# The cache copies of a decoder step: from the queue of loads to ScalarE's own queue

## The chip, the cores and the metric

One core of a Trainium2 chip runs the whole program. The metric is device time in microseconds of one execution; the median of three runs before the change is 1448.44 us (1447.27 to 1450.13).

## The reference

One inference step of a one-layer decoder trunk, all in fp32, for one prompt of 256 tokens and 8 samples of 4 new tokens each (288 tokens of width 1024 together):

```
h = rmsnorm(x);  [q | k | v | u] = h @ w_in
A: 8 heads x 64, dilated window attention ((128,1), (512,4), (2048,16)) with a relative bias;
   samples attend to cache_k_win, cache_v_win (8 x 2048 x 512 each) and their own new rows
B: causal pooling over 2/4/8/16 positions, a small product, a scale
x += [A | B] @ w_out
x += cross-attention (4 heads x 256) to 256 memory tokens (samples: cache_mem_k, cache_mem_v)
x += top-4-of-32 mixture of experts, gate-up 1024 x 2048 and down 1024 x 1024 each
y = rmsnorm(x)
```

It also returns the samples' caches moved on by four rows: `k_win_sample[b] = concat(cache_k_win[b], k_new)[4:]`, and likewise for v. The rows that stay are 2044 x 512 floats for each of 8 samples and two caches: 16 blocks of 4.19 MB that are moved from HBM to HBM and touched by no engine. These are the copies that this document is about.

## The kernel before

Five programs, one for each engine (`@block.sync`, `gpsimd`, `scalar`, `vector`, `tensor`), are written out by hand in a fixed order and meet through semaphores. PE's products go through seven PSUM banks in the order of the list `jobs`; `take` (L339) waits until a bank has been read, `product` (L346) until it is full, `read_out` (L352) until it has been emptied.

The stages are: squares and norms of x; `w_in` (eight 1 MB chunks in the buffer `wide`, one k-slice each) times the tokens, with bias products ("toep") between the first four chunks of each prompt tile; pooling; a loop over eight units, in which unit b of the prompt's attention (scores, exponentials, values) runs beside sample b's window attention; `w_out`; cross-attention with `w_xq`, `cache_mem_k`, `cache_mem_v`, `w_xo`; routing; then 32 experts, for each of which `wide` (8.4 MB of gate-up in four loads) and `slim` (4.2 MB of down in two loads) are filled once more.

SP issues all loads, in one hardware queue that is worked in order. `slim` also holds, in turn, w_xk, w_xv, w_out, w_xq and w_xo (`slim_round`, L476). `window` (L501) loads a sample's keys or values as two 1 MB loads. In front of a load SP waits for the semaphore that says that its buffer is free.

The 32 copies (`pieces`, L434; half a block each, 2.09 MB) are issued by SP too: `copy(n)` (L471) issues the next n of them, and the list `COPIES` (L267) says how many at each point: 7 around the bias load, 2 behind the first windows, one in most samples' turns, 1, 2, 5, 2 and 2 through the out projection and cross-attention, and 6 between the two halves of expert 0's weights (L586). They stand in the queue of loads, each behind the loads that were issued ahead of it. POOL issues the stores of small results in a queue of its own, with descriptors written by software. ScalarE (ACT) issues no DMA. It squares, takes exponentials and empties PSUM banks; `root` (L722), `unit_exp` (L767), `unit_out` (L779), `keys_in` (L858) and the loop over `XUNITS` (L873) are its parts that the change touches. Nothing in the program waits for copies except SP at its end (L615).

Of the kernel before, what the change touches and what calls it, by code (L numbers as in the profile page):

```python
# [94 lines left out]
def build(nc, i, o):  # L95
# [5 lines left out]
    with ctx:  # L101
# [164 lines left out]

        COPIES = [7, 2, 1, 1, 1, 1, 1, 1, 2, 5, 2, 2, 6]  # L267
        ROUND_AT = {3: 1, 7: 2}
# [139 lines left out]
        stored = {n: sem(f"stored_{n}") for n in ("copies", "kv", "pool", "mk", "mv", "y")}  # L408
# [25 lines left out]
        pieces = []  # L434
# [19 lines left out]
        def _(sp):  # L454
# [15 lines left out]

            def copy(n):  # L471
                for _ in range(n):
                    dst, src = pieces.pop(0)
                    sp.dma_start(dst, src).then_inc(stored["copies"], 16)

            def slim_round(r):  # L476
# [13 lines left out]
            load(sp, "mem", hn[:, 0:2, :], i["mem_prompt"][0].rearrange("(t p) d -> p t d", p=P))  # L490
            copy(3)

            sp.wait_ge(toep_out, 32)
            skew = bass.AP(toep_dram.tensor, P - 1, [[HEADS * TOEP - 1, P], [TOEP, HEADS], [1, SEQ]])
            load(sp, "toep", bias, skew)
            copy(COPIES.pop(0) - 3)

# [13 lines left out]
            window(kwin[1], i["cache_k_win"], 1, k_in[1])  # L511
            copy(COPIES.pop(0))
            for b in range(1, DEC_B):
                if b + 1 < DEC_B:
                    sp.wait_ge(scored, b)
                    window(kwin[(b + 1) % 2], i["cache_k_win"], b + 1, k_in[(b + 1) % 2])
                if b in ROUND_AT:
                    slim_round(ROUND_AT[b])
                else:
                    copy(COPIES.pop(0))  # L520

                bb, use = place(("pv", b - 1))
                sp.wait_ge(bank_full[bb], use + 1)
                window(vwin, i["cache_v_win"], b, v_in)
            copy(COPIES.pop(0))

# [5 lines left out]
            for b in range(4):  # L532
                cache_mem(cmem[b], "cache_mem_k", b, ck_in[b])
            copy(COPIES.pop(0))
            slim_round(3)
# [7 lines left out]
            for b in range(4, DEC_B):  # L543
                bb, use = place(("trck", b - 4, 1, 1))
                sp.wait_ge(bank_full[bb], use + 1)
                cache_mem(cmem[b - 4], "cache_mem_k", b, ck_in[b - 4])
                if b == 5:
                    copy(COPIES.pop(0))
            for b in range(4, DEC_B):
# [3 lines left out]
            slim_round(4)  # L553
            copy(COPIES.pop(0))
            read_out(sp, "xpt", 3)
# [5 lines left out]
            load(sp, "wr", wr, i["w_router"][0].rearrange("(p k) n -> p k n", k=KC))  # L561
            copy(COPIES.pop(0))
            b, use = place(("pvxt", 1))
# [17 lines left out]
            def step0():  # L581

                sp.wait_ge(wide_used, 8)
                for c in range(4):
                    sp.dma_start(wide[:, 2 * c:2 * c + 2, :], gate_up(0, c)).then_inc(wide_in[2 * c], 16)
                copy(COPIES.pop(0))  # L586
                for h in range(2):
                    sp.wait_ge(slim_used, 4 * h + 4)
                    sp.dma_start(slim[:, 4 * h:4 * h + 4, :], down(0, h)).then_inc(slim_in[4 * h], 16)
# [9 lines left out]
            step0()  # L599
            copy(len(pieces))  # L600
            with sp.Fori(1, EXPERTS) as e:
# [111 lines left out]
        def _(act):  # L713
# [8 lines left out]
            def root(col, n, src, junk, wait_eps=False):  # L722

                link(A(junk, src, ACT.Square, accum_out=meansq[0:n, col:col + 1]))
                A(stat[0:n, col:col + 1], meansq[0:n, col:col + 1], ACT.Sqrt, bias=eps[0:n, :], scale=1.0 / D).then_inc(squares, 1)

            act.wait_ge(consts, 2)
            for t, (t0, n) in enumerate(TOK):
                act.wait_ge(loaded[f"x{t}"], 16)
                root(t, n, x[0:n, t, :], hn[0:n, t, :])  # L730

            for t in range(2):
                for h in range(4 * t, 4 * t + 4):
                    ps, s = product(act, "toep", h)
                    A(toep_sb[h // 5][:, h % 5, :], ps[:, 0:TOEP], ACT.Copy).then_inc(s, 1)
                for c in range(3):
                    ps, s = product(act, "qkv", t, c)
                    A(qkvn[:, c, t, :], ps[:, :], ACT.Copy, scale=HD ** -0.5 if c == 0 else 1.0).then_inc(s, 1)  # L738
# [85 lines left out]
            def late_values(b):  # L824
                act.wait_ge(v_in, 32 * (b + 1))
                late_rows(vwin, late_v)

            unit_exp(0)
            late_keys(0)
            for b in range(DEC_B):  # L830
                unit_pt(b)
                if b >= 2:
                    sample_out(b - 2)
                if b:
                    sample_exp(b - 1)
                    late_values(b - 1)
                for f in FILL[b, 0]:
                    fill(f)
                unit_out(b)
                if b + 1 < DEC_B:  # L840
                    unit_exp(b + 1)
                    late_keys(b + 1)
                for f in FILL[b, 1]:
                    fill(f)
# [6 lines left out]
            for t, (t0, n) in enumerate(TOK):  # L851
                if t == 1:
                    sample_out(DEC_B - 1)
                for part in ([("out", t, 0), ("out", t, 1)] if t < 2 else [("out", 2)]):
                    read_out(act, *part)
                root(5 + t, n, x[0:n, t, :], hn[0:n, t, :])

            def keys_in(b):  # L858
                for m in range(2):
                    ps, s = product(act, "trck", b, m, 0)  # L860
                    A(ktm[b % 2][:, 0:4, P * m:P * m + P], ps[:, :].rearrange("p (c n) -> p c n", n=P), ACT.Copy).then_inc(s, 1)

            act.wait_ge(stored["kv"], 64)
# [8 lines left out]
            A(px, sx_bank[:, 0:NMEM], ACT.Exp, bias=stat[:, 40:41], accum_out=stat[:, 41:42]).then_inc(xexp, 1)  # L872
            for u, (hp, qt) in enumerate(XUNITS):  # L873
                act.wait_ge(summed, 17 + u)
                ps, _ = product(act, "xs", u)
                for h in range(2):
                    ins = A(lg[u % 2][:, h, :], ps[:, 256 * h:256 * h + 256], ACT.Exp, bias=stat[:, 8 + 4 * (u % 2) + h:9 + 4 * (u % 2) + h],
                            accum_out=stat[:, 10 + 4 * (u % 2) + h:11 + 4 * (u % 2) + h])
                    if h == 0:
                        ins.then_inc(expd, 1)  # L880
                    else:
                        b_, _ = place(("xs", u))
                        ins.then_inc(bank_free[b_], 1)
                ps, s = product(act, "xpt", u)
                A(pT[u % 2].rearrange("p c n -> p (c n)"), ps[:, :], ACT.Copy).then_inc(s, 1)
                ps, s = product(act, "xo_", u)
                A(ta[:, 4 * hp:4 * hp + 4, P * qt:P * qt + P], ps[:, :].rearrange("p (c n) -> p c n", n=P), ACT.Copy).then_inc(s, 1)

            ps, s = product(act, "xpts")
            for m in range(2):  # L890
# [1009 lines left out]
```

## Time and profile before

| | |
|---|---|
| median of three runs | 1448.44 us |
| profiled execution, and its span | 1451.07 us, 1449.3 us |
| PE busy, DVE busy, ACT busy | 88%, 33%, 16% |
| DMA traffic | 562.83 MB, mean 388 GB/s |
| hardware queue of SP | 557.16 MB, 94.1% of 16 engines |
| software queue of POOL | 5.13 MB, 0.9% |
| copies: 16 of keys, 16 of values | 2044 KB each, issued by SP |

The busy shares are means over stages with different limits, so they don't say what bounds the kernel. The page's row of GB/s by slices of the span does say that there are two parts: in the first 15 of 40 slices (some 540 us) the rate changes between 252 and 395 GB/s, and from then on it is steady between 426 and 430. A DMA instruction's own time on SP is that of its issue, not of its transfer; "us to landing" runs from the issue until the bytes are there.

### The profile page before, as it was taken

What the parts mean: (1) busy time and instruction counts of PE and PEld (TensorE: products, weight loads), DVE (VectorE), ACT (ScalarE), POOL (GpSimd) and SP (SyncE); (2) the same over time, 40 slices, a digit from 0 to 9 for tenths busy, and PEclk for the clock granted to TensorE, in tenths of its full rate; (3) what the DMA queues carried; (4) which work ended last, traced back from release to release, by engine and by line L of the source; (5) the groups of instructions that cost most, each with busy time, mean ns of one, the idle gap of its engine ahead of it and who ended that gap; (6) DMA issues with size and microseconds to landing.
All of it is one profiled execution on the core that took longest, in us unless ns stands there. A gap on an engine that the chain in (4) does not pass through costs nothing.

```text
span 1449.3 us, 16480 instructions
## 1 busy us (share of the span) xinstructions
PE 1274.4 (88%) x6397; PEld 530.7 (37%) x6397; DVE 479.3 (33%) x1020; ACT 238.5 (16%) x467; POOL 67.2 (5%) x69
## 2 busy tenths in 40 slices
PE   7985978899779799999999899899998999989996
PEld 4352333347554433333333333333332333333332
DVE  2038989631413523122221231213212222123124
ACT  2135343220221111100010011011010001001102
POOL 1010000002202400000000000000000000000000
PEclk9985988799999699999999999999999999999999
DMA  9979698799989999999999999999999999999993
GB/s 352 360 257 365 252 384 349 290 352 377 339 311 391 336 395 430 427 428 426 427 429 430 429 427 429 430 428 428 428 428 430 428 427 428 430 429 427 428 428 141
DMA packets 51212, 562.83 MB, mean 388 GB/s; under 512 B 6501, under 2 KB 8645, under 8 KB 20349
## 3 DMA queue, kind: packets, MB, share of 16 engines
q1 hardware_dynamic: 49589, 557.16, 94.1%
q0 software_dynamic: 1584, 5.13, 0.9%
q8 instruction: 26, 0.43, 0.1%
q14 instruction: 13, 0.11, 0.0%
HBM read 556.15 MB, written 73.28 MB: 434 GB/s over the span
## 4 chain that ended last, share of the span: by engine, by line
DMA 49%; PE 38%; DVE 10%; issue 1%; ACT 1%; SPq 0%; DVEq 0%
DMA wide<-in_w_gate_up 48%; PE bank L1816 11%; PE bank L1511 3%; PE bank L1400 3%; PE bank L1532 3%; PE bank L1845 2%; PE bank L1554 2%; PE bank L1618 2%; DVE small L1120 2%; DVE wide L1117 1%; PE bank L1416 1%; DMA wide<-in_cache_mem_k 1%; PE bank L1669 1%; DVE wide L1118 1%; PE bank L1798 1%
## 5 line engine op out<-in xcount | busy, mean ns | idle before, releaser
L1816 PE MATMUL bank<-wide,att 128*64 128x512 f32 x2048 | 463.7, 596 | 60.5 <-DMA wide<-in_w_gate_up 60.3
L1816 PEld LDWEIGHTS bank<-wide,att 128*64 128x64 f32 x2048 | 139.1, 136 | 365.1 <-issue 228.0
L1845 PE MATMUL bank<-slim,att 128*64 128x512 f32 x1024 | 226.8, 595 | 0.0
L1322 DVE TENSOR_SCALAR att<-bank 128x512 f32<-128x512 f32 x32 | 22.1, 691 | 471.4 <-PE bank L1816 471.4
L1845 PEld LDWEIGHTS bank<-slim,att 128*64 128x64 f32 x1024 | 70.6, 137 | 152.2 <-issue 149.2
L1301 DVE TENSOR_TENSOR x<-x,bank 128x512 f32<-128x512 f32 x68 | 46.6, 685 | 233.0 <-PE bank L1798 226.4
L920 ACT ACTIVATE att<-att 128x512 f32<-128x512 f32 x32 | 20.2, 630 | 520.0 <-DVE att L1322 520.0
L1798 PE MATMUL bank<-tb,att 128*128 128x512 f32 (+1 forms) x192 | 84.7, 611 | 1.8 <-issue 1.3
L929 ACT ACTIVATE tb<-bank 64x512 f32<-64x512 f32 x64 | 37.8, 591 | 234.1 <-PE bank L1845 233.7
L1532 PE MATMUL bank<-slim,ta 128*128 128x512 f32 x128 | 58.2, 608 | 0.0
L1120 DVE TENSOR_REDUCE small<-wide 128x24 f32<-128x1536 f32 x32 | 56.1, 1753 | 1.1
L1765 PE MATMUL bank<-att,mkT 128*128 128x128 bf16 x408 | 46.7, 224 | 1.4 <-DVE att L1252 1.4
L1554 PE MATMUL bank<-wide,pr 128*32 128x512 f32 x192 | 35.1, 886 | 12.9 <-DVE pr L1095 12.9
L1765 PE MATMUL bank<-att,ta 128*128 128x128 bf16 x408 | 46.2, 223 | 0.0
L1400 PE MATMUL bank<-wide,ta 128*128 128x512 f32 x96 | 43.8, 603 | 0.8 <-ACT att L738 0.8
L817 ACT ACTIVATE wide<-wide 32x512 f32<-32x512 f32 x64 | 40.1, 626 | 6.1 <-DMA wide<-in_cache_v_win 5.1
L1117 DVE TENSOR_TENSOR wide<-wide,bank 128x1024 f32<-128x1024 f32 x32 | 38.8, 1211 | 2.2 <-ACT wide L817 2.0
L1532 PEld LDWEIGHTS bank<-slim,ta 128*128 128x128 f32 x128 | 24.2, 194 | 33.2 <-issue 33.2
L1765 PEld LDWEIGHTS bank<-att,mkT 128*128 128x128 bf16 x408 | 28.6, 100 | 15.2 <-issue 14.6
L1329 DVE TENSOR_TENSOR att<-att 128x512 f32<-128x512 f32 x32 | 33.4, 1045 | 1.1
L1618 PE MATMUL bank<-ta,slim 128*128 128x288 f32 x128 | 31.3, 407 | 0.7 <-DVE ta L986 0.7
L925 ACT ACTIVATE att<-bank 128x512 f32<-128x512 f32 x32 | 19.1, 597 | 74.9 <-PE bank L1836 74.9
(271 smaller groups left out, 1131.8 us busy)
## 6 DMA issues: line engine op xcount, KB each, us to landing
wide<-in_w_gate_up SPq DMA_DIRECT2D x128, 2048.0 KB, 25.5
slim<-in_w_down SPq DMA_DIRECT2D x64, 2048.0 KB, 22.0
out_k_win_sample<-in_cache_k_win SPq DMA_DIRECT2D x16, 2044.0 KB, 24.3
out_v_win_sample<-in_cache_v_win SPq DMA_DIRECT2D x16, 2044.0 KB, 29.0
wide<-in_cache_k_win SPq DMA_DIRECT2D x16, 1024.0 KB, 9.6
wide<-in_cache_v_win SPq DMA_DIRECT2D x16, 1024.0 KB, 6.8
wide<-in_w_in SPq DMA_DIRECT2D x8, 1024.0 KB, 14.8
wide<-in_cache_mem_k SPq DMA_DIRECT2D x8, 1024.0 KB, 19.7
```

Of the source, the lines that this page charges most:

```text
L1117: V.tensor_tensor(prod[:, 0:2, :], pair, ps[:, :].unsqueeze(1).broadcast_to([P, 2, AW]), ALU.mult)
L1120: link(V.tensor_reduce(S_[b % 2][:, :, t, :], prod.rearrange("p k (h d) -> p k h d", d=HD), AX.X, ALU.add))
L1301: ins = V.tensor_tensor(dst, dst, bk[:, :], ALU.add)
L1400: ins = M(tk[c][0][:, :], ta[:, k, P * t:P * t + P], wide[:, k, 512 * c:512 * c + 512], start=k == 0, stop=k == KC - 1)
L1511: ins = M(tk[h][0][0:n, :], left[:, k, t0:t0 + n], slim[:, k, 512 * h:512 * h + 512], start=k == 0, stop=k == KC - 1)
L1532: ins = M(ps[:, :], ta[:, k, P * t:P * t + P], slim[:, k, 512 * h:512 * h + 512], start=k == 0, stop=k == KC - 1)
L1554: ins = M(ps[g, :], flat[:, kind, :], vwin[:, 8 if kind == 2 else 4 * kind + t, :], start=k == 0, stop=False)
L1618: ins = M(ps[:, 0:T], slim[:, k, P * c:P * c + P], ta[:, k, :], start=k == 0, stop=k == KC - 1)
L1765: M(bk[:, c:c + 2 * CAP], hparts[t][:, s, P * k:P * k + P], onehot[:, t, :], start=t == 0 and s == 0, stop=False)
L1798: ins = M(out, back[buf][:, t0:t0 + m], ye[buf][:, 512 * h:512 * h + 512], start=True, stop=True)
L1816: ins = M(bk[half[h], :], rows[:, k, :], wide[:, k, c:c + 512], start=False, stop=k == KC - 1)
L1845: ins = M(bank_y[half[h], :], aT[:, f % 4, f // 4, :], slim[:, f, 512 * h:512 * h + 512], start=f == 0, stop=f == KC - 1)
```

## The change

`COPIES` and `copy` go, with all of SP's calls; SP's loads and waits stay as they are, in the same order. ScalarE gets a helper `copies(n)` that issues the next n pieces on its own hardware queue, and calls it at fixed points of its program without waiting for anything: 2 after the squares of x, 3 after the first four and 3 after the last four bias products, 2 ahead of the first exponentials, 1 in each of the eight units, 1 after each of the three squares behind the out projection, 1 after the keys of each of eight samples, and 1 ahead of each of the last three cross-attention units. That is 2+3+3+2+8+3+8+3 = 32, so the last call finds none left.

```
-        COPIES = [7, 2, 1, 1, 1, 1, 1, 1, 2, 5, 2, 2, 6]
...
-            def copy(n):
-                for _ in range(n):
-                    dst, src = pieces.pop(0)
-                    sp.dma_start(dst, src).then_inc(stored["copies"], 16)
...
-            copy(3)
...
-            copy(COPIES.pop(0) - 3)
...
+            def copies(n):
+                for _ in range(n):
+                    dst, src = pieces.pop(0)
+                    act.dma_start(dst, src).then_inc(stored["copies"], 16)
...
                 root(t, n, x[0:n, t, :], hn[0:n, t, :])
+            copies(2)
...
                     A(toep_sb[h // 5][:, h % 5, :], ps[:, 0:TOEP], ACT.Copy).then_inc(s, 1)
+                copies(3)
...
+            copies(2)
             unit_exp(0)
...
                 unit_out(b)
+                copies(1)
...
                 root(5 + t, n, x[0:n, t, :], hn[0:n, t, :])
+                copies(1)
 
             def keys_in(b):
...
+                copies(1)
...
             for u, (hp, qt) in enumerate(XUNITS):
+                if u:
+                    copies(1)
...
+            copies(len(pieces))
             ps, s = product(act, "xpts")
```

## Rows read from the trace of the kernel before

**Rows 1.** Page, the chain that ended last: shares of the span by engine.
```profile
DMA 49%; PE 38%; DVE 10%; issue 1%; ACT 1%; SPq 0%; DVEq 0%
```
**Rows 2.** Stretch in the expert stage: busy us (and count) by engine, PEclk, DMA share, GB/s.
```profile
535.00:565.00 30.00, 30.00 (x160) 11.10 (x155) 5.95 (x14) 2.82 (x5) 0.00 (x0) 1.00 1.01 429
```
**Rows 3.** Timeline of SP: start us, us, engine, line, operation, out<-in.
```profile
528.74 3.77 SPq L597 DMA_DIRECT2D slim<-in_w_down  x2
```
**Rows 4.** Waits up to 510 us: us in total, times, longest.
```profile
PE bank L1606 <- DMA wide<-in_cache_mem_k: 3.4, 1, 3.4
```
**Rows 5.** One tensor's instructions (key copies): issue time, ns min/median/max, first and last start.
```profile
L474 SPq DMA_DIRECT2D out_k_win_sample<-in_cache_k_win x16: 515/591/2366, 30.9 to 441.7; - x16
```
**Rows 6.** DMA view of 48 to 54 us; only copies are in flight.
```profile
DMA packets 48, 2.09 MB, mean 349 GB/s; under 512 B 16, under 2 KB 16, under 8 KB 16
```
**Rows 7.** DMA view, 85 to 95 us: queue, packets, MB, share of 16 engines.
```profile
q1 hardware_dynamic: 64, 3.14, 96.0%
q0 software_dynamic: 64, 0.26, 6.6%
```
**Rows 8.** DMA view of 297 to 300 us; SP loads cache_mem_k, POOL stores mv.
```profile
q0 software_dynamic: 161, 0.64, 52.1%
q1 hardware_dynamic: 166, 0.62, 50.3%
```
**Rows 9.** Page, DMA issues: KB, us from issue to landing.
```profile
scr<-in_c_xdiag SPq DMA_DIRECT2D x1, 520.0 KB, 3.3
```
**Rows 10.** Timeline of ACT, at the points where the change puts copies.
```profile
11.45 0.29 ACT L725 ACTIVATE small<-meansq,eps 32x1 f32<-32x1 f32 x1
...
134.40 2.54 ACT L817 ACTIVATE wide<-wide 32x512 f32<-32x512 f32 x4
...
187.82 0.28 ACT L782 ACTIVATE tb<-bank 128x128 f32<-128x128 f32 x1
...
316.27 0.30 ACT L725 ACTIVATE small<-meansq,eps 128x1 f32<-128x1 f32 x1
...
323.17 2.00 ACT L861 ACTIVATE att<-bank 128x512 f32<-128x512 f32 x4
...
371.41 0.60 ACT L861 ACTIVATE att<-bank 128x512 f32<-128x512 f32 x1 [0.39 <-PE bank L1606]
```
**Rows 11.** Timeline of SP: the loads of the prediction's steps.
```profile
4.57 4.35 SPq L464 DMA_DIRECT2D wide<-in_w_in  x8
...
107.89 0.69 SPq L503 DMA_DIRECT2D wide<-in_cache_k_win  x1
...
182.29 3.70 SPq L484 DMA_DIRECT2D slim<-in_w_xv  x8
...
316.38 3.78 SPq L484 DMA_DIRECT2D slim<-in_w_xq  x8
...
371.84 3.27 SPq L530 DMA_DIRECT2D wide<-in_cache_mem_k  x2
```
**Rows 12.** Landing times of one tensor's loads: w_in, then w_xv.
```profile
DMA to landing us min/median/max: 7.9/14.8/21.8
...
DMA to landing us min/median/max: 6.6/10.9/13.5
```
**Rows 13.** Timeline of PE, at the products that use these loads.
```profile
19.87 2.84 PE L1400 MATMUL bank<-wide,ta 128*128 128x512 f32 x6
...
34.32 10.57 PE L1400 MATMUL bank<-wide,ta 128*128 128x512 f32 x24
...
197.15 7.13 PE L1532 MATMUL bank<-slim,ta 128*128 128x512 f32 x16
...
330.72 14.55 PE L1618 MATMUL bank<-ta,slim 128*128 128x288 f32 x59 [0.70 <-DVE ta L986]
...
384.91 3.27 PE L1606 MATMUL bank<-ident,wide 128*128 128x128 f32 x16 [3.40 <-DMA wide<-in_cache_mem_k]
...
431.49 3.75 PE L1694 MATMUL bank<-scr,wide 128*128 128x16 f32 x32
```

More of the change, by code:

```diff
@@ L511, in _ @@
             window(kwin[1], i["cache_k_win"], 1, k_in[1])
-            copy(COPIES.pop(0))
             for b in range(1, DEC_B):
@@ L518, in _ @@
                     slim_round(ROUND_AT[b])
-                else:
-                    copy(COPIES.pop(0))
                 bb, use = place(("pv", b - 1))
@@ L524, in _ @@
                 window(vwin, i["cache_v_win"], b, v_in)
-            copy(COPIES.pop(0))
             sp.wait_ge(scored, DEC_B)
@@ L533, in _ @@
                 cache_mem(cmem[b], "cache_mem_k", b, ck_in[b])
-            copy(COPIES.pop(0))
             slim_round(3)
@@ L546, in _ @@
                 cache_mem(cmem[b - 4], "cache_mem_k", b, ck_in[b - 4])
-                if b == 5:
-                    copy(COPIES.pop(0))
             for b in range(4, DEC_B):
@@ L553, in _ @@
             slim_round(4)
-            copy(COPIES.pop(0))
             read_out(sp, "xpt", 3)
@@ L561, in _ @@
             load(sp, "wr", wr, i["w_router"][0].rearrange("(p k) n -> p k n", k=KC))
-            copy(COPIES.pop(0))
             b, use = place(("pvxt", 1))
@@ L585, in step0 @@
                     sp.dma_start(wide[:, 2 * c:2 * c + 2, :], gate_up(0, c)).then_inc(wide_in[2 * c], 16)
-                copy(COPIES.pop(0))
                 for h in range(2):
@@ L599, in _ @@
             step0()
-            copy(len(pieces))
             with sp.Fori(1, EXPERTS) as e:
```

## The prediction

> **What bounds the kernel now.** I read the page first. Its chain of waits [rows 1] gives 49% to DMA, 38% to PE, 10% to DVE and 1% to ACT, and by line nearly all of the DMA part is the gate-up weights. The stretches by time show where that lies: from about 535 us on the queues move 429 GB/s at a DMA share of 1.01 [rows 2], and an expert's 12.58 MB at that rate are 29.3 us. This stage is bound by bytes that the change doesn't touch. Its start is set by PE: SP issues the weights of the next expert as PE frees those of this one, and the issue at 528.74 us [rows 3] waits for PE's down products of expert 0. So the end is the time at which PE begins expert 0 plus a fixed rest, and the change is worth what it moves that beginning.
>
> Before it, the chain is PE, DVE and ACT work. Of all waits up to 510 us one for a DMA holds PE where it counts: 3.4 us for a tile of cache_mem_k [rows 4], a load that stood behind copies. That is the whole prize. The six copies that SP issues beside expert 0's weights run while PE still routes; taking them away frees DMA, and PE gains nothing.
>
> **The change part by part.** SP loses 32 issues of about 0.59 us [rows 5]; it spends most of its time waiting, so this is worth nothing. ScalarE gets them: 0.52 us each at best, 2.4 us at worst by the same row; I take 0.59. Most stand ahead of long waits of ACT. On the path I count the two ahead of the first exponentials (1.2 us, in step 3) and 1 us at the cross-attention units.
>
> The disputed cost is what a copy does to loads once it has a queue of its own. No row shows SP's and ACT's queues together, but POOL's queue beside SP's is shown. Alone, copies take 48 packets in 6 us, 16 of them semaphores [rows 6]: 32 packets of 65 KB over 16 engines, so 3.1 us a packet and, with two packets per engine, 6.2 us a copy. Between 85 and 95 us POOL's stores stood beside copies: 64 store packets of 4 KB went through against 3.14 MB, 48 packets, of copies [rows 7]. Where both queues had 4 KB packets they shared evenly, 161 to 166 [rows 8]. So the engines take the queues in turn, packet by packet, and a queue of 4 or 8 KB packets gets one through for each 65 KB. In SP's queue a copy waited behind the loads issued earlier; from ACT's it goes ahead of them. A pair costs 3.1 us plus 0.15 us (4 KB) or 0.31 us (8 KB) at the rate of rows 2. The bounds: if loads go first they are delayed by nothing; if copies go packet by packet, by all copies in flight. I take packet by packet, the nearest rows. xdiag lands 3.3 us after its issue [rows 9] though its 0.53 MB take 1.2; of the other 2.1 I put half ahead of the bytes and half behind.
>
> The Trainium skill, "DMA: Bandwidth & Descriptors", section "Queues, rings and completion order", has an engine take the queue rows in turn by packets of typically 9 to 17 descriptors. Rows 7 and 8 agree on the turns, but show single pieces of 4 and 65 KB alternating. By the page's packets a whole load would pass per copy (second rival).
>
> Step by step, in times of before, each against the moment at which PE or ACT needs the load:
> 1. *w_in.* ACT is done with the squares at 11.7 us and issues 2 copies [rows 10]. The eight chunks, issued from 4.57 us in 0.54 us steps [rows 11], land 7.9 to 21.8 us after issue [rows 12]: at 12.5 us and every 2.54 us. PE needs chunk k at 19.87+3.61k [rows 13]. Four copy packets put 12.4 us on the chunks from the third (k=2) on, whose slack is 27.1-17.6 = 9.5: **3 us** (0 to 5).
> 2. *w_in's last chunk.* After the fourth bias product (34.9+3 us) ACT issues 3 copies, bytes from 39. Chunk 7 would land at 42.7, so its 8 packets are about to pass; PE needs it at 34.32+3+3x2.64 = 45.2 [rows 13]. If all eight are left it lands at 39+6x3.4+1.6 = 61, 16 late; if the copies start 3 us later, 0. I take the middle, **8**.
> 3. *Keys of sample 1.* Issued at 107.89 [rows 11] behind 4.2 MB of windows issued from 105 us, so its bytes start about 116. Two copies ahead of the first exponentials (bytes from 117.5) and one after the first unit make six copy packets, with some 12 of its 16 packets per engine left: 117.5+6x3.4+6x0.31+1 = 140.8. ACT reads it at 134.40 [rows 10], 135.6 with the two issues: 5, and 1.2 of issue: **6** (0 to 10).
> 4. *w_xv.* Issued from 182.29 [rows 11], its last chunk landing 13.5 us after issue [rows 12], about 199.1; PE starts at 197.15 [rows 13] and reads the eighth chunk 3.1 us later: 1.1 us of slack. The copy after unit 3 (188.1, [rows 10]) puts 6.2 in front, and the one before it is partly in the way: **6** (0 to 8). The copies of the other samples fall in the gap after the windows have landed; nothing.
> 5. *w_xq.* SP issues it at 316.38 [rows 11]. ACT issues a copy after the second tile's root (316.6), one after the third (323.3), two beside the keys (324.9, 326.6) [rows 10]: eight copy packets from 318 on, 8x3.25 = 26 us, to 344. Of w_xq's 64 packets per engine 12 get through; 52x0.15 = 8, plus 1: 353. PE needs the eighth chunk at 330.72+3.4 [rows 13]: **19** (0 to 22).
> 6. *cache_mem_k, sample 6.* Issued at 371.84 [rows 11]. ACT issues a copy at 372.0 [rows 10] and one every 2.9 us, four before PE is held: eight packets, 373.5+26, with 5 of its 16 packets left 0.8, plus 1 = 401.3, against 384.91 now [rows 13]: **16**. Where loads don't suffer, the present wait goes: -3.4 to 18.
> 7. *The tail of cross-attention.* Five more copies (31 us) follow within some 30 us, and SP's queue holds cache_mem_v and w_xo, 8 MB, 20 us, with xdiag behind them: 403+51 = 454 against the need at 431.49+16 [rows 13]: about **7** (0 to 13).
>
> POOL's bias stores also stand beside three copies, but what needs them comes 10 us later; nothing. With 1 us of issue the sum is 3+8+6+6+19+16+7+1 = 66. The profiled execution took 1451.07 us, 1.77 more than its span; +66 is 1517. The median of the runs is 2.6 lower: **1514 us**. After each step PE goes on as before; the stage of experts is only shifted.
>
> **The rivals.**
> *Faster or the same: loads keep their place*, because ACT's copies join the same queue behind what is issued, or get only idle time. Then the change doesn't do what it says of queues; step 6 gains its 3.4 us, less 1 to 2 us of issue on ACT: 1446 to 1448. It decides if w_xq lands by 330 us although four copies are issued beside it. Against it stand rows 7 and 8; for it, that no row has ACT's queue. In a sentence of the skill (same page, "Issuing engines are not separate DMA queues") issuing from several engines "will only save the time on the sequencer". By that alone SP would save waiting time and the total would stay at 1448.
> *A whole load per turn.* An engine passes all descriptors of a load between two copies. Step 6 turns into its gain, 3 and 7 shrink to 2 each, 2 to 3; 1, 4 and 5 stay: 3+3+2+6+19-3+2+1 = 33, so 1481. Against it: 161 to 166 in rows 8.
> *Bytes shared evenly.* w_xq (4.2 MB) is done when two copies are: 318+9.8+12.4+1 = 341, 7 late; step 6 gains 3; the others together 8: about 1460. Against it rows 7: 12 to 1 in bytes.
> *ACT held in its issues.* Two issues of SP take 3.27 us at 371.84 [rows 11], where its queue is long. If ACT's wait likewise, its products stand and the copies are thinned: some 10 us at each of three places, 1478.
>
> **How the numbers follow.** Packet by packet 0.66 (own range 1480 to 1542: steps 2, 3, 6 and 7 at their ends, and PE at its lower clock after long waits); a whole load per turn 0.09; even bytes 0.08; ACT held 0.06; loads keep their place 0.11, of which 0.06 faster and 0.05 the same. The range 1457 to 1542 leaves out the last and a tenth of the first. A measurement of this kernel tells 0.2% (2.9 us) from no change. Faster 0.06, same 0.05, slower 0.89.
>
> **What would show it.** In the profile after: a second hardware queue with 67 MB; PE idle for DMA some 20 us at the products with w_xq and again at the transposes of cache_mem_k, less at w_in, w_xv and the tail; expert 0 begun 66 us later; 29.3 us per expert as now. Wrong: w_xq landing about 10 us after its issue with copies beside it, or expert 0 begun within 10 us of now.

## The result, and the profile after

The changed kernel takes 1524.97 us (median of 4 runs, 1515.69 to 1525.82) against 1447.86 us before: a ratio of 1.0516, interval 1.048 to 1.0553. The forecast was 1514 in a range of 1457 to 1542. The profiled execution is the fastest of the four, 1515.69 us with a span of 1513.7, so a second one was taken (the first experiment; 1526.7 us, span 1524.8), and both are read here.

From the page of the changed kernel: the two hardware queues (packets, MB, share of 16 engines); the chain by engine, where [rows 1] had 49% for DMA and 38% for PE; the landing times of the copies and of w_in.

```profile
q1 hardware_dynamic: 48053, 490.18, 78.2%
q10 hardware_dynamic: 1536, 66.98, 11.8%
...
DMA 53%; PE 34%; DVE 9%; ACT 1%; issue 1%; SPq 1%; ACTq 0%; DVEq 0%; PEldq 0%
...
out_k_win_sample<-in_cache_k_win ACTq DMA_DIRECT2D x16, 2044.0 KB, 11.3
out_v_win_sample<-in_cache_v_win ACTq DMA_DIRECT2D x16, 2044.0 KB, 11.5
...
wide<-in_w_in SPq DMA_DIRECT2D x8, 1024.0 KB, 27.3
```

q10 is ScalarE's queue with the 67 MB. Copies land 11 us after their issue; the chunks of w_in, 14.8 us in the middle before [rows 12], now take 27.3.

Where the time goes is seen by setting the same instruction of both kernels side by side. In the table, "one" is the profiled execution of the changed kernel, "two" the second; the shifts are against before, and the last columns are what each step adds.

| Point (start, us) | before | one | two | shift one, two | step | adds: one, two | predicted |
|---|---|---|---|---|---|---|---|
| w_in products of the second tile | 45.66 | 51.06 | 55.85 | 5.4, 10.2 | 1 and 2 | 5.4, 10.2 | 11 |
| SP's load of sample 2's values | 175.26 | 181.56 | 192.93 | 6.3, 17.7 | 3 | 0.9, 7.5 | 6 |
| SP's load of w_xq | 316.38 | 328.40 | 338.09 | 12.0, 21.7 | 4 | 5.7, 4.0 | 6 |
| first transposes beyond w_xq | 369.21 | 405.48 | 415.83 | 36.3, 46.6 | 5 | 24.3, 24.9 | 19 |
| SP's load of c_xdiag | 422.92 | 479.74 | 488.02 | 56.8, 65.1 | 6 | 20.5, 18.5 | 16 |
| expert 0's first weights issued | 436.79 | 503.08 | 512.25 | 66.3, 75.5 | 7 | 9.5, 10.4 | 7 |
| end of the span | 1449.3 | 1513.7 | 1524.8 | 64.4, 75.5 | | | |

From the issue of expert 0's weights to the end it is 1012.5 us before and 1010.6 and 1012.5 after. The stage of experts is shifted and not lengthened; all that is lost is lost ahead of it.

PE's waits in the changed kernel (first execution, up to 580 us) that answer to [rows 4], and one of DVE's, with us in total, times and the longest:

```profile
PE bank L1601 <- DMA wide<-in_cache_mem_k: 19.9, 1, 19.9
...
DVE wide L1199 <- DMA scr<-in_c_xdiag: 18.8, 1, 18.8
...
PE bank L1613 <- DMA slim<-in_w_xq: 18.1, 3, 11.6
...
PE bank L1689 <- DVE wide L1199: 6.5, 1, 6.5
...
PE bank L1395 <- DMA wide<-in_w_in: 2.4, 1, 2.4
...
PE bank L1527 <- DMA slim<-in_w_xv: 2.0, 6, 0.8
```

One wait of 3.4 us has become 20 us at cache_mem_k, 18 at w_xq, and 6.5 for DVE, which itself waits 18.8 us for c_xdiag. And the reason, in the DMA view of 412 to 436 us, when the loads of cache_mem_k were in flight beside copies (queue, packets, MB, share of 16 engines):

```profile
q10 hardware_dynamic: 167, 7.33, 86.7%
q1 hardware_dynamic: 180, 0.74, 10.5%
```

167 packets of copies against 180 of loads: one for one, and in bytes ten for one. Each count holds the small packets that write semaphores, too. From 340 to 356 us, beside the copies at w_xq, it is 113 against 114.

SP is held in its issues as well: behind w_xq its four issues of cache_mem_v take 23.2 us, without a wait for a semaphore, and one of them alone 14.3. ScalarE's are not held: of its 32 none takes more than 0.71 us (timeline of SP; and the key copies' instructions: ns min/median/max, first and last start):

```profile
336.78 23.20 SPq L518 DMA_DIRECT2D wide<-in_cache_mem_v  x4
```

```profile
L711 ACTq DMA_DIRECT2D out_k_win_sample<-in_cache_k_win x16: 517/517/651, 11.9 to 456.7; - x16
```

### The profile page after: what moved, and what is told of

Its sections match the earlier page's. It is cut to its first block, busy times and chain, and to the rows that moved or that the text cites. A ratio compares the mean times of both kernels' runs of the same rounds, so it can differ in the third digit from the quotient of the medians.

```text
span 1513.7 us, 16480 instructions
## 1 busy us (share of the span) xinstructions
PE 1287.6 (85%) x6397; PEld 538.5 (36%) x6397; DVE 481.3 (32%) x1020; ACT 238.9 (16%) x467; POOL 67.3 (4%) x69
## 3 DMA queue, kind: packets, MB, share of 16 engines
q10 hardware_dynamic: 1536, 66.98, 11.8%
## 4 chain that ended last, share of the span: by engine, by line
DMA 53%; PE 34%; DVE 9%; ACT 1%; issue 1%; SPq 1%; ACTq 0%; DVEq 0%; PEldq 0%
DMA wide<-in_w_gate_up 45%; PE bank L1811 11%; PE bank L1506 3%; PE bank L1395 3%; PE bank L1840 2%; PE bank L1613 2%; DMA slim<-in_w_xq 2%; DMA wide<-in_cache_mem_k 2%; DVE small L1115 2%; PE bank L1527 2%; PE bank L1549 2%; DMA wide<-in_cache_k_win 2%; DMA wide<-in_w_in 2%; DVE wide L1112 1%; PE bank L1411 1%
## 5 line engine op out<-in xcount | busy, mean ns | idle before, releaser
L1317 DVE TENSOR_SCALAR att<-bank 128x512 f32<-128x512 f32 x32 | 22.1, 692 | 469.3 <-PE bank L1811 469.3
L1296 DVE TENSOR_TENSOR x<-x,bank 128x512 f32<-128x512 f32 x68 | 46.6, 685 | 233.2 <-PE bank L1793 226.6
L1613 PE MATMUL bank<-ta,slim 128*128 128x288 f32 x128 | 35.3, 438 | 19.0 <-DMA slim<-in_w_xq 18.1
L1549 PE MATMUL bank<-wide,pr 128*32 128x512 f32 x192 | 33.3, 847 | 10.4 <-DVE pr L1090 10.4
L1601 PE MATMUL bank<-ident,wide 128*128 128x128 f32 x128 | 19.1, 313 | 22.0 <-DMA wide<-in_cache_mem_k 19.9
L1613 PEld LDWEIGHTS bank<-ta,slim 128*128 128x128 f32 x128 | 25.7, 205 | 28.2 <-DMA slim<-in_w_xq 20.2
L1760 PEld LDWEIGHTS bank<-att,mkT 128*128 128x128 bf16 x408 | 28.7, 100 | 15.2 <-issue 14.6
## 6 DMA issues: line engine op xcount, KB each, us to landing
slim<-in_w_down SPq DMA_DIRECT2D x64, 2048.0 KB, 22.1
wide<-in_w_in SPq DMA_DIRECT2D x8, 1024.0 KB, 27.3
```

Source lines behind the costliest of these rows:

```text
L1296: ins = V.tensor_tensor(dst, dst, bk[:, :], ALU.add)
L1549: ins = M(ps[g, :], flat[:, kind, :], vwin[:, 8 if kind == 2 else 4 * kind + t, :], start=k == 0, stop=False)
L1613: ins = M(ps[:, 0:T], slim[:, k, P * c:P * c + P], ta[:, k, :], start=k == 0, stop=k == KC - 1)
L1760: M(bk[:, c:c + 2 * CAP], hparts[t][:, s, P * k:P * k + P], onehot[:, t, :], start=t == 0 and s == 0, stop=False)
```

## The experiments

**The changed kernel once more.** No edit.

> The changed kernel once more, for one profile. Its runs so far took 1515.7 us (the profiled one, in which the last chunk of w_in had passed before the second batch of three copies was issued) and four times 1522.6 to 1525.8. If the 9 us between them are step 2 (the last chunk of w_in meeting that batch), an execution of about 1524 us shows PE waiting some 9 us for w_in in the second half of the w_in products, beyond the 2.4 us seen, and later stages alike. Rival: the 9 us are lost in several later places, or by a lower clock, and the wait for w_in stays at 2.4 us. If the execution takes about 1515 us again, it tells nothing of this.

It took 1526.7 us. The products with w_in on PE, this run first, then the first execution of the changed kernel (start, duration, and in brackets the idle time and what ended it):

```profile
50.33 4.75 PE L1395 MATMUL bank<-wide,ta 128*128 128x512 f32 x6 [6.42 <-DMA wide<-in_w_in]
```

```profile
30.87 4.46 PE L1395 MATMUL bank<-wide,ta 128*128 128x512 f32 x6 [2.44 <-DMA wide<-in_w_in]
```

Here the last chunk meets the second batch of copies: 6.4 us of waiting and six products in 4.75 us where 2.84 is usual, 8.3 together. In the other execution the third chunk was late, as step 1 has it, and the last had passed. But step 2 is not all of the difference: ScalarE also waits for the keys of sample 1, which it did not in the first execution. So step 3 comes and goes as well.

```profile
151.51 2.54 ACT L805 ACTIVATE wide<-wide 32x512 f32<-32x512 f32 x4 [6.05 <-DMA wide<-in_cache_k_win]
```

**One batch behind the w_in products.**

```
-                copies(3)
+                if t:
+                    copies(3)
                 for c in range(3):
                     ps, s = product(act, "qkv", t, c)
...
+                if t == 0:
+                    copies(3)
```

> The changed kernel with one batch moved: the three copies that ScalarE issues before it empties the first tile's w_in products are issued after them, when all of w_in has landed; the other 29 stay. If step 2 makes the difference of 9 us among runs of the changed kernel, all runs take 1514 to 1518 us and lie within 3 us of each other, the ratio to the changed kernel's median 0.994 to 0.997. Rival (the spread has another cause): runs of about 1524 us remain.

1519.92 us (1515.39 to 1521.6), ratio to before 1.0486 (1.0461 to 1.0511). No run takes 1524 any more, but the runs spread over 6 us and their median lies 2 us above the range expected. In the profile the wait for the last chunk is gone, PE begins the second tile 2.6 us late, and ScalarE's wait for the keys of sample 1 (5.93 us) is there. So step 2 is shown as a part of the loss. That it is a part of the spread rests on four runs of each kernel, whose intervals overlap; that the rest of the spread is step 3 fits the three profiles read so far and was not tested by itself.

**Copies in small rows, first try.** 512 rows of 4088 B instead of 32 of 65 KB, on ScalarE's queue and, as a control, on SP's (the part of the line that changes).

```
- ... .rearrange("(c a n) -> c a n", c=2, a=32)[h]
+ ... .rearrange("(c a n) -> c a n", c=2, a=512)[h]
```

> The changed kernel, each copy cut into 512 rows of 4088 B instead of 32 of 65 KB; places, queue and bytes as changed. Theory (the DMA engines alternate between the two hardware queues packet by packet, so the size of a copy's packet sets how far it pushes the loads back): copies and 4 KB loads share the bytes about evenly, w_xq is some 7 us late instead of 22, the wait of 18 us for cache_mem_k of sample 6 goes, w_xv stays some 6 late, the others small: about 1465 us, 1455 to 1475. Rival (a copy's bytes go ahead of the loads whatever their packets): unchanged, 1515 to 1525. A second rival: with 512 packets each the copies fill ScalarE's ring, its issues last microseconds, and the time lies between.

> The kernel before, its copies in SP's queue, with the same rows of 4088 B: the control of the run with small rows. In one queue the size of a packet gives no turn away, so both theories expect the time of before, 1445 to 1452 us, unless small rows make a copy slower in itself, which would show as a wait for loads behind copies that is longer than the 3.4 us of before.

1529.22 us (ratio 1.0539, 1.0491 to 1.0587), and 1447.35 us for the control (1.0001, 0.9983 to 1.0019). Read by themselves these would kill the theory of turns. But the page of the first says why not:

```profile
q10 hardware_dynamic: 1536, 66.98, 11.7%
```

The same 1536 packets as before the edit. Rows that touch each other in memory were joined again, and the two runs tell nothing of the size of packets; they are a third execution of the changed kernel and a second of the kernel before.

**Small rows that can't be joined.** Each copy takes every second row of its block.

```
- ... .rearrange("(c a n) -> c a n", c=2, a=32)[h]
+ ... .rearrange("(a c n) -> c a n", c=2, a=512)[h]
```

> The run with 512 contiguous rows left the packets as they were (48 of each copy, 1536 in all), so it asked nothing. Here each copy takes every second row of 4088 B of its block, 512 rows that don't touch, which can't be joined; queue, places and bytes as changed. Expected first of the page: some 17,000 packets in ScalarE's queue instead of 1536. Theory (the engines alternate between the two hardware queues packet by packet): the shares are even in bytes, w_xq is some 7 us late instead of 22, the wait of 20 us for cache_mem_k of sample 6 goes, w_in and the keys of sample 1 lose at most 3, w_xv stays some 6 late, the tail some 5: about 1468 us, 1455 to 1480. Rival (copies go ahead of loads whatever the size of their packets): 1515 to 1530. Second rival: so many packets fill ScalarE's ring, its issues last microseconds, and ScalarE's waits for its own queue are the loss.

> The control: the same strided rows of 4088 B, the copies in SP's queue as before the change. In one queue the packet's size decides no turn, so the time of before is expected, 1445 to 1452 us. If strided rows make the copy itself slower than 6.2 us, the loads behind copies are late: more than 3.4 us of waiting for cache_mem_k, and 1455 us or more; then the run on ScalarE's queue is to be read against this one.

1650.48 us on ScalarE's queue (ratio 1.1387, 1.1352 to 1.1423) and 1660.24 on SP's (1.1465, 1.143 to 1.15). Both numbers expected are far off, for a reason in the copies themselves. DMA view of the control from 48 to 54 us, to be held against [rows 6]; only copies are in flight:

```profile
DMA packets 324, 1.27 MB, mean 211 GB/s; under 512 B 14, under 2 KB 14, under 8 KB 324
```

In strided packets of 4 KB copies move at 211 GB/s instead of 349. So the time cannot be compared with 1465. Nor can the two totals be compared with each other. Timeline of SP, first of the run on ScalarE's queue, then of the control:

```profile
637.41 2.16 SPq L568 DMA_DIRECT2D wide<-in_w_gate_up  x4
```

```profile
577.50 1.85 SPq L585 DMA_DIRECT2D wide<-in_w_gate_up  x4
```

Up to the issue of expert 0's weights the run on ScalarE's queue takes 60 us more than the control; from there to the end they take 1010.4 and 1077.3 us, as six of SP's slow copies stand there ahead of expert 0's down weights. And PE still waits 21.6 us for w_xq, where the theory expected that load some 7 us late. Whether the loss shrinks with the size of the packets this pair does not show, since the slow copies hold the loads up in either queue.

What it does show is the turn. From the run on ScalarE's queue, 428 to 452 us, w_xq and cache_mem_v beside copies:

```profile
q10 hardware_dynamic: 710, 2.84, 59.2%
q1 hardware_dynamic: 624, 2.30, 45.2%
```

Again about one for one in packets (from 432 us on 569 to 570), and now the bytes are about even too. At both sizes the turn is one packet. The second rival is there as well: several of ScalarE's issues last 5 to 19 us, and its queue has 3% of the chain.

**Four copies left out, at w_xq or at cache_mem_k.** The first kernel changes the calls behind the roots and in `keys_in`, the second that in `keys_in` alone; `skip(n)` drops the next n pieces, which are then missing from the returned caches, and SP's last wait is lowered by four copies.

```
-                copies(1)
+                (skip if t else copies)(1)
...
-                copies(1)
+                (skip if b < 2 else copies)(1)
```

```
-                copies(1)
+                (skip if 2 <= b < 6 else copies)(1)
```

> The changed kernel without the four copies that stand beside the load of w_xq (after the second and third root of the norms behind the out projection, and after the keys of samples 0 and 1); these four aren't done at all. Theory (step 5: the wait for w_xq is made by these four): PE's wait for w_xq, 18 us and more in the changed kernel, is gone and all later waits stay as they are: 20 to 24 us less than the changed kernel, a ratio to before of 1.033 to 1.040. Rival (the late loads only change their place: what w_xq regains is lost again at cache_mem_k, as all copies still go ahead of that): less than 8 us.

> The changed kernel without the four copies after the keys of samples 2 to 5, which stand beside the load of cache_mem_k of samples 6 and 7; these four aren't done at all. Theory (step 6): PE's wait of 20 us for cache_mem_k is gone, with it what is left of the 3.4 us of before, and the loads of the tail, which queue behind it, are early enough to lose a part of their wait as well: 20 to 27 us less than the changed kernel, a ratio to before of 1.032 to 1.040. Rival (the tail's wait takes the place of the one removed): less than 8 us.

1500.98 us (1.0371, 1.0331 to 1.041) and 1499.85 us (1.0345, 1.0307 to 1.0384): 24 and 25 us less than the changed kernel, the first uncertain by some 6 us, as its four runs lie between 1489.78 and 1508.11. PE's waits for w_xv, w_xq and cache_mem_k, as far as there are any, first without the copies at w_xq, then without those at cache_mem_k:

```profile
PE bank L1604 <- DMA wide<-in_cache_mem_k: 20.6, 1, 20.6
...
PE bank L1530 <- DMA slim<-in_w_xv: 0.8, 5, 0.2
```

```profile
PE bank L1616 <- DMA slim<-in_w_xq: 17.8, 3, 8.3
...
PE bank L1530 <- DMA slim<-in_w_xv: 2.1, 6, 0.8
```

Each edit takes its own wait away whole and leaves the other where it was. From the issue of w_xq to that of c_xdiag, 106.5 us before, it takes 149.9 in the second execution of the changed kernel and 127.2 and 127.8 in these two: about 22 us each, added up without loss. Neither rival holds; these two steps are independent. PE's wait for c_xdiag, by way of DVE, is 4.7 and 4.9 us in these two against 6.5 and 7.7, which is about the rest.

**All copies on ScalarE's queue, in the gaps.** All 32, in 65 KB packets, with `copies(n)` at other places only. The main ones, in the order of the program: behind the w_in products of the two tiles, in the units, in the products with w_xq, behind the last keys, in the routing (seven).

```
+                if t == 0:
+                    copies(3)
...
+            copies(4)
...
-                copies(1)
+                copies({0: 3, 2: 0, 3: 0}.get(b, 1))
...
+                copies({1: 2, 4: 1}.get(c, 0))
...
-                copies(1)
+                copies(2 if b == DEC_B - 1 else 0)
...
+                    copies(len(pieces))
```

> All 32 copies on ScalarE's own queue, as 65 KB packets, but issued at places of its program where no load that PE or ScalarE soon needs is in flight: 3 and 4 behind the w_in products of the two prompt tiles, 3 in unit 0, 1 in units 1, 4, 5, 6 and 7, 1 ahead of the out projection, 2 behind its last norm's root, 3 in the w_xq products, 2 behind the last keys, 1 at two cross-attention units, 7 when cross-attention is over. Theory (the loss of the change is only what stands in front of loads that are needed soon): the waits for w_in, the keys of sample 1, w_xv, w_xq, cache_mem_k and the tail are gone or under 2 us each, and the time is that of before or, as the old wait of 3.4 us goes too, a little less: 1443 to 1452 us, ratio 0.997 to 1.002. Rival (ScalarE's issues or a second queue cost something in themselves, wherever they stand): above 1460.

1456.39 us (1447.2 to 1461.23), ratio 1.0047 (1.0026 to 1.0068). Neither theory's number: 69 of the 77 us are back, and 8 are not. Timeline of SP in its profiled execution (span 1457.2):

```profile
436.69 2.60 SPq L568 DMA_DIRECT2D wide<-in_w_gate_up  x4
...
505.40 0.35 SPq L576 DMA_DIRECT2D wide<-in_w_gate_up  x1
```

Before, these stand at 436.79 and 505.54. So up to here the loss is gone entirely, and a second queue as such cost nothing here. But from 436.69 to the end it takes 1020.5 us, where all other profiled executions with packets of 65 KB, of either kernel or of an experiment, lie between 1009.7 and 1012.5. The difference stands ahead of the last seven copies, which go out at 466.6 us. DMA view of 459.6 to 467 us:

```profile
DMA packets 1, 0.01 MB, mean 1 GB/s; under 512 B 0, under 2 KB 0, under 8 KB 0
```

7.4 us in which nothing moves, though 14.7 MB of copies are waiting to be issued. Before the change six copies stood in SP's queue behind expert 0's gate-up and went on at once.

**The last seven earlier.** The same kernel, two of these copies behind the last read of cross-attention, five behind the first root of the routing:

```
             for g in range(2):
                 ps, s = product(act, "pvxt", g)
...
+            copies(2)
...
                 root(16 + t, n, x[0:n, t, :], hn[0:n, t, :])
+                copies(len(pieces))
...
-                    copies(len(pieces))
```

> The run with the copies in the gaps, with only its last seven moved: two go out behind the last read of cross-attention (some 435 us), five behind the first root of the routing (some 456 us), where that run issued all seven at 467 us. In that run expert 1's weights were issued at 505.4 us as before the change, but the DMA engines had stood still from 459.6 to 467 us, and the end came 8 us later than before. Theory (from about 436 us on the DMA engines have more to move than the rest of the span can hold, so every idle microsecond of theirs there is lost at the end): no such gap, and the 8 us go: 1446 to 1452 us, ratio 0.998 to 1.002. Rival (the copies beside the weights of the first experts cost this from ScalarE's queue wherever they stand, since they go ahead of those): 1454 to 1462, as in that run.

1448.73 us (1439.69 to 1453.78), ratio 1.0007 (0.9986 to 1.0027). As the theory had it, not the rival: from expert 0's weights to the end it is 1010.8 us again. The whole loss of the change is undone without giving up ScalarE's queue. That it is faster than before is not shown; its runs spread over 14 us, which the last section takes up.

**The prize of 3.4 us.** Two edits of the kernel before, all copies on SP's queue: one copy taken from in front of cache_mem_k to the first batch; and, without touching the first batch, one from there and one from beside expert 0 to idle stretches.

```
-        COPIES = [7, 2, 1, 1, 1, 1, 1, 1, 2, 5, 2, 2, 6]
+        COPIES = [8, 2, 1, 1, 1, 1, 1, 1, 2, 4, 2, 2, 6]
...
+        COPIES = [7, 2, 1, 1, 1, 2, 1, 1, 2, 4, 3, 2, 5]
```

> The kernel before, all copies in SP's queue, with one copy taken from the five ahead of the keys of memory of samples 4 to 7 and issued with the first batch instead. Theory (the one wait for a DMA in the kernel before, 3.4 us for cache_mem_k of sample 6, is made by the copies that stand in front of that load): it goes, 3 us less, ratio 0.997 to 0.999, 1444 to 1447 us. Rival (the wait is the load's own time or another copy's): the wait stays and the time is that of before within 0.1%.

> The kernel before, all copies in SP's queue, with two copies taken to stretches in which its DMA engines stood idle: one of the five ahead of the memory keys of sample 6 to sample 5's turn (idle 230 to 240 us), one of the six beside expert 0's weights to the place behind w_xo (idle 412 to 420 us). Theory: the wait of 3.4 us for cache_mem_k goes, this time without a cost at the front (the first batch stays at seven), and the DMA engines have 6 us less to move after 436 us: 2 to 5 us less than before, 1443 to 1446 us, ratio 0.9965 to 0.9985. Rival (what is gained at a wait ahead of the experts is lost at a later one): within 0.1% of before.

1448.29 us (0.9991, 0.9979 to 1.0004) and 1447.93 us (0.9997, 0.9981 to 1.0012). Both forecasts of a gain missed: in both profiles the wait for cache_mem_k is gone, and the time has not moved beyond its uncertainty. The control with joined rows, which is the kernel before in its packets, shows how little was to be had:

```profile
361.75 7.19 DVE L1172 COPY att<-tb 128x32 f32<-128x32 f32 x8 [30.07 <-ACT tb L867]
```

```profile
384.51 1.97 PE L1606 MATMUL bank<-ident,wide 128*128 128x128 f32 x16 [0.90 <-DMA wide<-in_cache_mem_k]
```

PE comes to these products behind eight small copies of DVE. They took 4.71 us in the first profile of before, and PE then waited 3.40 for the load: 8.1. Here they took 7.19 and the wait was 0.90: 8.1 again. The load lands when it lands, and what the wait is worth is what the work ahead of it leaves of those 8.1 us. The "whole prize" was 0.9 to 3.4 us, by execution.

## Why the prediction was right where it was, and where it was not

*What bounds the kernel* held: one stage bound by bytes, whose start sets the end, and every loss ahead of it carried to the end undiminished (75.5 us at 512.25 us, 75.5 at the end of the second execution). That taking the six copies beside expert 0's weights away gains nothing held too: 1010.6 and 1012.5 us against 1012.5. What the prediction did not see is that the DMA engines have no slack there either: standing still for 7.4 us with copies left over cost 8.

*The mechanism*, turns by packet, read from POOL's queue beside SP's [rows 7, 8], held for ScalarE's queue: 167 packets against 180. The Trainium skill, "DMA: Bandwidth & Descriptors", section "Queues, rings and completion order", has the turns too; that a turn would pass 9 to 17 descriptors, by which the second rival's whole loads would have gone through, is not what these rows show, where pieces of 65 KB and of 4 KB go one for one, and in the strided run 4 KB and 4 KB likewise.

*Step 1* (3) and *step 2* (8): 5.4 together in one execution, 10.2 in the other, against 11. Of the 5.4, PE lost 1.3 before the first of these products, and 4.1 at the third chunk, in the wait of 2.44 us and in products that took 4.46 us instead of 2.84. Which of the two steps is paid changes from run to run. Step 2 was put at the middle between 0 and 16; three executions with the changed kernel's packets lie at 0, at 8.3 and, in the run with contiguous small rows, at 14.6 (12.47 of waiting, and six products in 5.00 us).

*Step 3* (6): a wait of 6.05, 5.45 and 5.93 us for these keys in three executions, none in the first. Right in size and place, but not in every run.

*Step 4* (6): 5.7 and 4.0 in total. The place is half wrong. PE waited only 2.0 us for w_xv; the rest came a unit later, when ScalarE waited for the keys that SP had queued behind it, in a place for which the prediction wrote "nothing":

```profile
229.61 2.54 ACT L805 ACTIVATE wide<-wide 32x512 f32<-32x512 f32 x4 [5.70 <-DMA wide<-in_cache_k_win]
```

*Step 5* (19) is the term that was too small by most: 24.3 and 24.9, and 24 when its four copies were left out. The wait itself is 18.1 us, as predicted. What the step left out stands around it (timeline of PE in the changed kernel, first execution):

```profile
342.99 0.72 PE L1613 MATMUL bank<-ta,slim 128*128 128x288 f32 x2 [0.88 <-DVE ta L981]
355.30 1.33 PE L1613 MATMUL bank<-ta,slim 128*128 128x288 f32 x2 [11.59 <-DMA slim<-in_w_xq]
361.93 1.33 PE L1613 MATMUL bank<-ta,slim 128*128 128x288 f32 x2 [5.31 <-DMA slim<-in_w_xq]
364.44 31.93 PE L1613 MATMUL bank<-ta,slim 128*128 128x288 f32 x122 [1.18 <-DMA slim<-in_w_xq]
403.62 1.94 PE L1624 MATMUL bank<-att 128*32 128x256 f32 x16 [7.25 <-DVE att L1167]
```

The 128 products, which stand in one piece of 31.28 us before, last from 342.99 to 396.37, 22.1 us more: the waits, and products that run slower around them. Two of them take 1.33 us after a wait and 0.72 ahead of it, and the granted clock from 343 to 365 us is 0.54. Then comes a wait of 7.25 us for DVE's small copies, 5.35 before (last section); that part changes between executions, and is 7.82 in the control with contiguous small rows. The prediction had the lower clock in its range and not in its sum.

*Step 6* (16): 20.5 and 18.5. The wait is 19.9 and 20.0 us where it was 3.4, so 16.5 more, as the term has it. The other 2 to 4 us are mostly products that run slower around the wait: the sixteen transposes at its end take 3.68 us (3.27 before) and, in both executions, so do the sixteen that open the step (2.61 before), where such a group takes 1.97 otherwise. The mechanism and the place are shown by the run without the four copies, 25 us faster.

*Step 7* (7): 9.5 and 10.4. In the first execution the wait for c_xdiag is 6.5 us on PE, near the 7. The rest is the clock once more: the products behind it took 6.98 us where [rows 13] has 3.75, at a granted clock of 0.50 from 494 to 502 us, behind the wait of 6.5 us, against 0.94 from 431 to 436 us before, where no such wait stood ahead: that is, at 1.2 GHz throughout instead of 2.4 for the most part.

```profile
494.55 6.98 PE L1689 MATMUL bank<-scr,wide 128*128 128x16 f32 x32 [6.52 <-DVE wide L1199]
```

The sum was 66. The profiled execution lost 64.4 of its span, which looks exact and is not: it missed most of steps 2 and 3, 11 us less than the sum has, and paid 12 more in steps 5 to 7. An execution near the median loses 75.5. So the median came out 11 us above the forecast, and the failed terms are steps 5, 6 and 7 (42 together, measured 54.3 and 53.8): they counted how late a load lands, not what PE does around a wait.

*The rivals.* Loads keep their place: refuted by the waits. A whole load per turn and even bytes: refuted by the packet counts. ScalarE held in its issues: refuted for packets of 65 KB, 0.52 us in the middle and 0.71 at most, in a kernel in which one issue of SP took 14.3.

## What to carry to other kernels

A second queue was no lower priority here: the DMA engines gave each queue one packet in turn, so a background copy in 65 KB packets took ten bytes for each byte of the loads beside it. Such a copy should be issued where no load that somebody soon waits for is in flight, or stay behind the loads in their own queue. When the stage after is bound by bytes, look for idle DMA time at its start as well: copies that came too late cost there what the DMA engines stood still for, 8 us for 7.4. A wait read in one profile is worth only what a second profile of the same kernel still shows of it.

## What the runs showed of the hardware that was not expected

*Row shapes are not packets.* 512 rows that touch became the same 32 packets; with a stride between rows they became 512, and a copy fell from 349 to 211 GB/s.

*Two queues make the time vary.* Of the kernels that were run 12 times, the two with all copies on SP's queue spread over 7 and 4 us, the two with copies in the gaps on ScalarE's queue over 14 each, at nearly the same medians in three of the four. The difference is less than these four say: the kernel before spread over 9 and 11 us in two series of 23 runs, and the control with contiguous small rows over 10 in ten. But it stays in the standard deviations, 1.2 to 3.3 us in these five series on SP's queue and 4.6 and 4.8 in the two on ScalarE's. A cause that fits: which load a copy's packet meets changes with a microsecond, as steps 2 and 3 of the changed kernel show. Whether DVE has to stand for POOL, below, is another, of some 4 to 6 us. The two were not separated.

*DVE stands while POOL works.* The eight copies of DVE named above take 0.78 us in the profiled execution of the last kernel on ScalarE's queue, and 4.2 to 7.2 us in the profiles of the others with packets of 65 KB. In that one alone of these POOL has no work at the time: its splitting of b_gate_up starts at 369.55 us, behind them. The strided run on ScalarE's queue bears it out: the copies take 0.78 us there too (third fence), and POOL's first work after 101 us of waiting is at 502.99 us. In the control with contiguous small rows POOL works through them (second fence):

```profile
360.92 0.78 DVE L1170 COPY att<-tb 128x32 f32<-128x32 f32 x8 [30.16 <-ACT tb L860]
```

```profile
356.73 8.19 POOL L669 TENSOR_TENSOR att<-att 32x2048 f32<-32x2048 f32 x2 [8.74 <-issue]
364.98 3.84 POOL L672 CAST att<-att 32x2048 bf16<-32x2048 f32 x2
368.91 4.07 POOL L673 TENSOR_TENSOR att<-att 32x2048 f32<-32x2048 f32 x1
```

```profile
498.92 0.78 DVE L1167 COPY att<-tb 128x32 f32<-128x32 f32 x8 [58.35 <-ACT tb L859]
```

In the control the DVE copies begin at 361.75 and end at 368.94, just when POOL's two casts end; one of the eight lasts 3.20 us, the middle one 0.17 as in the other run, so they stand for most of that time. The Trainium skill, "SBUF — State Buffer", section "SBUF: two separate sides", says that these two engines share a pair of ports as "an exclusive lock, not a bandwidth split"; the rows agree in that one stands while the other works. PE waits for these copies (5.35 us before the change), so POOL's work at another time could take some 4 to 6 us off the path, an estimate from 0.78 against 4.71 and 7.19. With packets of 65 KB it was seen in one execution, the third fastest of twelve, in which expert 0's weights were issued at 429.60 us, 7.2 earlier than before the change. It was not tried by itself.
